# The first chunk of the second block's query layer from the input times the gain, with the norm's factor applied as the sum leaves PSUM

### What is the reference?

```python
h = h + gate * ((silu(conv(a)) * b) @ w_down)          # last feed-forward of the first block
x = h * rsqrt(mean(h * h) + EPS) * final_g              # output of the first block
hn = x * rsqrt(mean(x * x) + EPS) * norm_in_g           # norm "in2" of the second block
q_sb, k_sb, v_sb, gate_sb, ... = split(hn @ w_in)       # 1024 inputs, layers of 512 columns
q_sb is used as q_sb * 64 ** -0.5
```

### What does the change do?

During the last down projection ScalarE and VectorE also split `h` times the joint gain, without the norm's factor, into `xg_hi` and `xg_lo`, one tile per chunk. The 48 matmuls of `sb_q0` take these instead of `xn_hi` and `xn_lo`, in three parts (channel tiles 0 to 1, 2 to 4, 5 to 7), with the norm's sums and the spreading of the factor between the parts. VectorE, no longer ScalarE, empties the query's PSUM banks, after the eight tiles of the norm, and multiplies by the factor and by 64 ** -0.5; for that it first copies the factor from PSUM to SBUF. The split of the chunk for `sb_k0` on VectorE moves ahead of the norm's tiles, and the tiles of norm "final" move behind that of the chunk for `sb_v0`.

```diff
+    xg_hi, xg_lo = at("xg_hi", 44, [P, DT, S], F32R), at("xg_lo", 60, [P, DT, S], F32R)
...
 TensorE
-        norm_stat("in2")
-        layer("sb_q0", xn_hi, xn_lo, (xl, XTILE["in2"]))
-        layer("sb_k0", xn_hi, xn_lo)
+        n = FIRST["sb_q0"]
+        product("sb_q0", n // 2, n % 2, xg_hi, xg_lo, (gx_lo, 0), None, (0, 2))
+        norm_sums("in2")
+        product("sb_q0", n // 2, n % 2, xg_hi, xg_lo, (gx_lo, 0), None, (2, 5))
+        norm_spread("in2")
+        product("sb_q0", n // 2, n % 2, xg_hi, xg_lo, (gx_lo, 0), None, (5, 8))
+        layer("sb_k0", xn_hi, xn_lo, (xl, XTILE["in2"]))
         layer("sb_v0", xn_hi, xn_lo, rows=True)
...
 ScalarE, in each chunk of the last down projection, ahead of the split of a chunk
                             square2(1, m, b, row(h, m), col(par, m + PCOL["final_g"]))
+                            A(row(xg_hi, m), row(h, m), ACT.Copy, scale=col(gain[:, 0], m)).then_inc(gx_hi, 1)
...
 ScalarE, after the norm
-        layer("sb_q0", copy_out(b_q, HD ** -0.5), early=True)
         layer("sb_k0", copy_out(b_k))
...
 VectorE, in each chunk of the last down projection, ahead of the split of a chunk
                             add_square2(0, i * tiles + r, b)
+                            m = i * tiles + r
+                            dve.wait_ge(gx_hi, m + 1)
+                            V.scalar_tensor_tensor(row(xg_lo, m), row(h, m), col(gain[:, 0], m), f32(row(xg_hi, m)), ALU.mult, ALU.subtract).then_inc(gx_lo, 1)
...
 VectorE, after the down projection
         norm_stat("in2")
-        TT(gain[:, 0], par[:, PCOL["final_g"]:PCOL["final_g"] + DT], par[:, PCOL["norm_in_g"]:PCOL["norm_in_g"] + DT], ALU.mult).then_inc(rc2, 1)
+        split_next(FIRST["sb_q0"])
         norm_spread("in2")
-        dve.wait_ge(rc2, 3)
         norm_tiles("in2", lambda m: h[:, m], lambda m: gain[:, 0, m:m + 1], hi=xn_hi, lo=xn_lo, bank=6)
-        split_next(FIRST["sb_q0"])
-        layer("sb_q0", early=True)
-
+        n = FIRST["sb_q0"]
+        V.tensor_copy(sq[:, 0], ps[:, 6]).then_inc(rs_ready, 1)
+        dve.wait_ge(rs_ready, 1)
+        for r in range(2):
+            dve.wait_ge(done[n % 2], done_value(n // 2, r))
+            STT(b_q[:, r], ps[:, n % 2 * 2 + r], HD ** -0.5, sq[:, 0], ALU.mult, ALU.mult).then_inc(evac[n % 2], 1)
+        layer("sb_k0")
         norm_tiles("final", lambda m: h[:, m], lambda m: pcol("final_g", m), dst=lambda m: h[:, m])
-        layer("sb_k0")
         layer("sb_v0")
```

More of the change, by code:

```diff
@@ L248, in build_in @@
     acth, actl = sem("acth"), sem("actl")
+    gx_gain, gx_hi, gx_lo, rs_ready = sem("gx_gain"), sem("gx_hi"), sem("gx_lo"), sem("rs_ready")
     fw_hi, fw_lo, masked = sem("fw_hi"), sem("fw_lo"), sem("masked")
@@ L1276, in down @@
                             split(j + 1, b)
+                if squares == "in2":
+                    act.wait_ge(gx_gain, 1)
                 with act.Fori(0, DT // 2 - 1) as i:
@@ L1956, in down @@
                             ada_loop(i * 2 + 52, b)
+                if squares == "in2":
+                    TT(gain[:, 0], par[:, PCOL["final_g"]:PCOL["final_g"] + DT], par[:, PCOL["norm_in_g"]:PCOL["norm_in_g"] + DT],
+                       ALU.mult).then_inc(gx_gain, 1)
+                    dve.wait_ge(gx_gain, 1)
                 with dve.Fori(0, DT // 2 - 1) as i:
```

### Where does the old version spend its time?

The page is one execution under the profiler, slowest core; times in us unless marked ns, Lnnn a source line. Parts: engine busy times, 40 slices in busy tenths (PEclk is TensorE's granted clock), DMA queues, the critical chain, the costliest instruction groups (busy, mean ns, idle before and its releaser), DMA issues.

```text
span 1782.1 us, 25437 instructions
## 1 busy us (share of the span) xinstructions
PE 1675.9 (94%) x9800; PEld 1330.5 (75%) x9800; DVE 1075.6 (60%) x1671; ACT 713.6 (40%) x1077; POOL 88.6 (5%) x130
## 2 busy tenths in 40 slices
PE   5969989999999999999989999999999999898997
PEld 2858778888888767777668888888776777675786
DVE  8899876665566665655565553455555654646443
ACT  4432433332233343444443332333436764544331
POOL 0052200000000000000000000000000000000000
PEclk9989999999999999999989999999989999999999
DMA  8342652434433435343123223222322111211131
GB/s 344 103 103 73 236 201 100 150 133 159 165 141 115 154 122 178 130 131 108 38 75 114 94 71 110 103 94 64 124 72 72 61 59 51 74 55 59 60 118 47
DMA packets 48821, 198.79 MB, mean 112 GB/s; under 512 B 8112, under 2 KB 13072, under 8 KB 35424
## 3 DMA queue, kind: packets, MB, share of 16 engines
q1 hardware_dynamic: 36064, 154.52, 25.2%
q0 software_dynamic: 12672, 43.10, 7.2%
HBM read 192.71 MB, written 4.23 MB: 111 GB/s over the span
## 4 chain that ended last, share of the span: by engine, by line
PE 79%; DVE 6%; ACT 6%; issue 5%; DMA 1%; POOL 1%; SPq 1%; DVEq 0%; ACTq 0%; POOLq 0%
PE ps L499 24%; PE ps L500 23%; PE ps L501 23%; ACT w_hi L933 3%; PE ps L590 2%; PE ps L603 2%; PE ps L615 2%; PE ps L758 2%; DVE w_lo L1390 1%; DMA ada<-in_ada_k 1%; ACT pw L1038 1%; PE ps L734 1%; POOL Mtz L318 1%; DVE h L1477 1%; PE ps L674 0%
## 5 line engine op out<-in xcount | busy, mean ns | idle before, releaser
L499 PE MATMUL ps<-xn_hi,w_lo 128*128 128x512 f32 x1264 | 509.1, 403 | 23.0 <-DVE xn_lo L1527 9.6
L501 PE MATMUL ps<-xn_hi,w_hi 128*128 128x512 f32 x1264 | 497.2, 393 | 0.0
L500 PE MATMUL ps<-xn_lo,w_hi 128*128 128x512 f32 x1264 | 496.9, 393 | 0.0
L1390 DVE TENSOR_TENSOR w_lo<-raw,w_hi 128x2048 fp32r<-128x2048 f32 (+4 forms) x147 | 312.1, 2123 | 226.5 <-ACT w_hi L933 226.3
L933 ACT ACTIVATE w_hi<-raw 128x2048 fp32r<-128x2048 f32 (+4 forms) x147 | 260.5, 1772 | 129.3 <-PE ps L501 120.3
L499 PEld LDWEIGHTS ps<-xn_hi,w_lo 128*128 128x128 f32 x1264 | 240.4, 190 | 82.6 <-issue 21.6
L501 PEld LDWEIGHTS ps<-xn_hi,w_hi 128*128 128x128 f32 x1264 | 240.0, 190 | 51.8
L500 PEld LDWEIGHTS ps<-xn_lo,w_hi 128*128 128x128 f32 x1264 | 240.7, 190 | 46.4
L499 PE MATMUL ps<-act_hi,w_lo 128*128 128x512 f32 x352 | 139.7, 397 | 2.4 <-DVE w_lo L1390 2.4
L501 PE MATMUL ps<-act_hi,w_hi 128*128 128x512 f32 x352 | 139.2, 396 | 0.0
L500 PE MATMUL ps<-act_lo,w_hi 128*128 128x512 f32 x352 | 139.2, 395 | 0.0
(11 more groups left out here) (383 smaller groups left out, 2408.0 us busy)
## 6 DMA issues: line engine op xcount, KB each, us to landing
raw<-in_weights SPq DMA_DIRECT2D x95, 1024.0 KB, 4.9
adaw<-in_ada_w POOLq DMA_DIRECT2D x64, 512.0 KB, 4.7
raw<-in_weights SPq DMA_DIRECT2D x18, 768.0 KB, 4.2
raw<-in_weights SPq DMA_DIRECT2D x16, 640.0 KB, 3.9
ada<-in_ada_k SPq DMA_DIRECT2D x8, 1024.0 KB, 17.9
rot<-in_ada_w POOLq DMA_DIRECT2D x16, 512.0 KB, 5.1
fbias<-f_dram SPq DMA_DIRECT2D x16, 256.0 KB, 4.0
raw<-in_weights SPq DMA_DIRECT2D x8, 512.0 KB, 3.5
```

What stands on the lines that cost most here:

```text
L499: pe.matmul(bank, lo_w, hi_x, start=start, stop=False)
L500: pe.matmul(bank, hi_w, lo_x, start=False, stop=False)
L501: return pe.matmul(bank, hi_w, hi_x, start=False, stop=stop)
L1390: V.tensor_tensor(w_lo[:, b, 0:words], raw[:, b, 0:words], f32(w_hi[:, b, 0:words]), ALU.subtract).then_inc(split_lo, 1)
```

### How long did it take before?

| what | value |
|---|---|
| time, median of 3 | 1786.77 us (1784.97 to 1787.08) |
| the profiled execution's own time | 1783.77 us |
| its span in the profile | 1782.1 us |
| TensorE matmul busy | 1675.9 us (94%) |
| VectorE busy | 1075.6 us (60%) |
| ScalarE busy | 713.6 us (40%) |
| granted TensorE clock, mean | 0.979 |

### What was expected?

The prediction took TensorE to bound the kernel except at the seam. Its terms, 7.0 - 1.2 - 0.3 - 0.9 = 4.6 us of gain, gave 1782.2 us, range 1780.2 to 1784.8.

### Did it help?

Change in run time: -0.3%.

| | median us | lowest to highest |
|---|---|---|
| before, seven times, the three of the prediction's base among them | 1784.98 | 1783.35 to 1787.08 |
| with the change, seven times | 1779.86 | 1776.56 to 1781.72 |

The ratio is 0.997, with a 95% interval of 0.996 to 0.998: 5.1 us, or 0.3%, faster. The profiled execution took 1781.51 us, its span is 1779.8 us.

A forecast was written before the change was run, and what follows sets the result against it.

The forecast's parts named there:

- The main cause: At the seam, 48 query matmuls fill TensorE's gap, so the key layer starts at about 1304.4: 7.0 us saved.
- TensorE's own work in the gap: Between down and key layer: three groups of eight narrow matmuls and two of four transposes, about 5.2 us.
- The spell at the lower clock: On TensorE after the norm's sums: 0.9 us given back, of the 2.2 that the spell costs before.
- The loss in the down chunks: ScalarE's added tile, about 0.6 us, ahead of the next weight split: 0.2 per chunk over six chunks, 1.2 us.
- The wait of the value layer: Behind the key layer: VectorE's split ends at 1315.3, just when TensorE wants the value chunk; 0.3 us given back.
- The strongest other side: Added ScalarE and VectorE tiles land whole on eight down chunks, 11.0 against 7.0 us: 1790.8 us; slower given 0.04.

### Why was the prediction right in the direction and wrong in the size?

The prediction gave 4.6 us of gain, from 1786.77 to 1782.2 us with a range of 1780.2 to 1784.8. The kernel took 1779.86 us, 0.3 us below the range, and gained 5.1 us over the kernel before.

**The main cause held.** In the kernel before 10.1 us lay between the down layer and the query. In them TensorE had only about 5 us of narrow matmuls and transposes; for the rest it waited while ScalarE and VectorE formed the norm's factor and its tiles. The change puts the query's 48 matmuls there: from the last update of `h` to the first key matmul 23.03 us became 16.22. Of these 6.8 us the down layer, in which the added tiles are made, gave back 1.8. With the sums and the spreading put ahead of the query again, but the query still reading its own tiles, the same stretch took 19.82 us; the total was 1783.08 against 1785.4 us, where the interval of the ratio (0.9982 to 1.0001) includes no change, so the stretch carries this reading. Freeing the query from the norm's tiles, and a shorter spell (a run of matmuls at the lower clock level, 0.43 us apart instead of 0.23), are worth 3.2 us of the stretch, and filling the gap the other 3.6.

**The step that failed is the base and the edge of the range.** The forecast was subtracted from a median of three times, 1786.77 us, which themselves lay 2.1 us apart (1784.97 to 1787.08). Over seven times, these three among them, the kernel before had a median of 1784.98, and over 25 executions in later comparisons 1785.4, from 1781.98 to 1789.33. Of the 2.3 us between the forecast and the measured time, 1.8 are this base and 0.5 the gain; from 1784.98 the same sum gives 1780.4, and a range as wide around that holds the measured time. The profiles show where such differences come from: the kernel before, run twice, took 451.1 and 453.6 us behind the first value matmul with the same instructions, 13.7 and 18.9 us of it at the lower clock level, and unchanged code ahead of the down layer moved its start between 1237.0 and 1240.2 us over eight profiles. A lower edge 2.0 us under the forecast left less room than the base alone can move.

**The terms of the sum were off as well, in both directions.**
- TensorE's own work in the gap, the sums and the spreading, was put at 5.2 us, the durations of its records before, added up. After the change it takes 2.60 + 0.79 = 3.4 us. About 1.0 us of the difference is the spreading: its two records of four transposes took 1.11 and 1.06 us before, at a granted clock of 0.50, and 0.60 each after, at 1.00. The other 0.8 is overlap: the records after still add up to 4.2 us, but each starts before the one ahead of it ends.
- The spell at the lower clock was put at 0.9 us. It costs about 1.6: the stretch takes 16.22 us with it, in two profiles of the changed kernel, and 14.46 or 14.47 in two kernels that show none (one without the added tiles, one with them behind the weight split), and 0.1 of that difference is a pause ahead of the first query matmul.
- The two together, 7.0 - 0.9 = 6.1 us of gain, measured 6.8.
- The loss in the down chunks was put at 1.2 us, 0.2 in each of six. It is 1.82, and comes as 0.6 us at every second chunk boundary, three times: the ScalarE copy stands ahead of the rounding of the next weights and delays them by its full step of 0.61 us, and the other boundary of each pair has the slack back. With the tiles alone added to the kernel before the down layer took 51.19 us, without them 49.35, and with them moved behind the weight split 49.32.
- The wait of the value layer was put at 0.3 us and is 0.03: VectorE's split ends at 1318.25, TensorE starts that layer at 1318.53.

So the sum of 6.1, -1.2 and -0.3 us was 4.6, and the stages of the two profiles give 6.8, -1.8 and -0.03, which is 4.96. That the two sums come within 0.4 us of each other is partly luck: errors of 0.7 and 0.3 us one way and 0.6 the other nearly cancel.

**The strongest other side did not come.** It was that both added tiles of all eight down chunks, 11 us in all, land whole on the path of TensorE, which would have given 1790.8 us. VectorE's tile fits into its wait for ScalarE, and of ScalarE's eight only three delays of 0.6 us reach TensorE. But the place of the tiles costs more than those: in the profiles the kernel with the tiles behind the split is 3.6 us shorter from the first update of `h` to the first key matmul (63.79 against 67.39), half of it in the down layer, half behind it, mostly by the spell that is then absent. Its median was 1775.95 us; but the kernel without the added tiles, as short in both stretches (49.36 and 14.46), had 1779.05, so the totals do not show how much of that median is the place of the tiles.

What brings the spell stays open. Both executions of the changed kernel have three pauses of 0.54 us in the down layer, and the spell; the two kernels that fill the gap without such pauses have no spell. But the pauses also put the sums about 2.0 us later (53.9 us behind the first update of `h`, where the two kernels without pauses have 51.9), and in the changed kernel the clock fell 0.4 and 0.5 us behind the end of the sums. No run puts the sums later without the pauses, so the pauses and the moment of the sums are not told apart.

### What carries over to other kernels?

A factor per token commutes with a matmul over channels, so the first layer behind a norm can run on the input times the gain while the factor is formed, and take the factor as its sum leaves PSUM; the gain is the idle gap that it fills. Put what prepares its input behind the next weight split, not ahead: slack of a fifth of a microsecond is no room for a tile of 0.6. When a change is worth a few tenths of a per cent, take the spread of the kernel before's own times into the range before the terms.

### What did the runs show of the hardware?

- The granted clock fell to its lower level (0.50, 1.2 GHz) in the seam of the changed kernel, although TensorE had no idle stretch there: it had the 24 matmuls of one column for 2.60 us, at a clock of 1.00, and before them three pauses of 0.54 us in the down layer. In a kernel without the pauses the same 24 matmuls were followed by full rate, 1.00 over 13 us. The Trainium skill, page "TensorE: Matmul & The Clock Gate", section "What's actually happening", states that the gate follows how busy the array has recently been. A fall right behind the narrow matmuls fits that; what sets the two cases apart is not shown here.
- From the first of the eight float32 transposes of the spreading to the query matmul behind them passed 1.62 us at a granted clock of 0.50 (with the sums and the spreading ahead of the query) and 0.79 at 1.00 (the changed kernel), so a small stage's price depends on what runs around it.
- Executions with the same matmuls differ in how long TensorE is granted only the lower level. From the first value matmul to the last norm, eight profiles took 449.4 us with 10.2 us at that level, up to 455.1 with 22.3; all eight lie in the order of that time, and the three with 17.1 us at the lower level lie within 0.2 us of each other.
